# Standing norms, columns, gates and weight loads of a hybrid layer beside other stages

## The edit

- Modulation: the first norm's squares, sum, reciprocal, root and scaled halves are made between the pieces of the modulation; x is loaded after the second modulation piece, and the first raw FFN weights at the end of these loads.
- The second norm of the third block and the last recurrent columns move from windows of their own, or from behind the last keys, to the front of the third block's FFN window, with the second scan behind. Their token shift is a task of its own, behind the last keys.
- In the shifts the value columns come first, and turning the values and the norms of the keys (`Early`) stand beside them instead of in `Inputs`, which falls from 15 to 11 slots. GpSimd multiplies the keys by their factor.
- The gates become a task in front, after attention, with the third scan behind; it then loads the first 7 pieces of own weights. Its pieces have the size of before, and the own part starts at the merge.
- The scans' rates go from 0.9 each to 0.75, 1.9 and 0.9 front steps for each tick.

The diff, cut to its core:

```diff
 RW_TILES = 15
 T_K, T_V, T_W, T_A, T_G = 4, 8, 12, 13, 14
-STREAMS = T_G - T_K
+
+STREAM = [*range(T_V, T_W), *range(T_K, T_V), T_W, T_A]
+STREAMS = len(STREAM)
+V_STREAMS = T_W - T_V
 GROUPS = [(0, S_OT), (S_OT, S_OT + 4), (S_OT + 4, SLOTS)]
...
+                    load_x(sp, k, 0)
+            for n in range(FF_RAW):
+                weights.load(sp, n)
 
         @block.gpsimd
...
+            def scaled(kt):
+                act.wait_ge(xn_ready, kt + 1)
+                if kt >= 2:
+                    act.wait_ge(lo_ready, kt - 1)
+                for to in (h[:, kt % 2], hi[:, kt]):
+                    for a, n, v in first.segs:
+                        mm = act.activation(to[:, a:a + n], xn[:, kt, a:a + n], ACT.Identity, bias=k.mod[:, kt, v:v + 1],
+                                            scale=k.gain[:, 0, v, kt:kt + 1])
...
+            copy(0)
+            copy(1)
+            act.wait_ge(k.x_loaded, XB[0])
+            for kt in range(KT):
+                act.activation(squares[:, kt], x[:, kt], ACT.Square).then_inc(squared, 1)
+            copy(2)
+            act.wait_ge(inv_ready, 1)
+            act.activation(rstd[:], inv[:], ACT.Sqrt).then_inc(rstd_ready, 1)
+            copy(3)
+            act.wait_ge(gained, 2)
+            for i in range(SCALE_END, N):
+                n = KT // (N - SCALE_END)
+                for kt in range((i - SCALE_END) * n, (i - SCALE_END + 1) * n):
+                    scaled(kt)
+                copy(i)
+
...
+            piece(0)
+            piece(1)
+            turn(0)
+            piece(2)
+            turn(1)
+            for kt in range(KT):
+                pe.wait_ge(squared, kt + 1)
+                mm = pe.matmul(ps[:, 4, 0:first.tn], k.ones[:], squares[:, kt], start=kt == 0, stop=kt == KT - 1)
+            mm.then_inc(summed, 1)
+            turn(2)
+            piece(3)
+            turn(3)
+            piece(4)
+            piece(5)
+            turn(4)
+            turn(5)
 
         @block.vector
...
+class Early(Task):
+
+
+
+    length = 13
+
+    def __init__(self, k, inputs):
+        self.k, self.of, self.group = k, inputs, inputs.group
+
+    def act(self, act):
+        k, sem, of, group, g, n = self.k, self.k.sem, self.of, self.group, self.group.g, self.group.n
+
+        def token_values(c):
+            act.wait_ge(sem["vt_ready"], of.i0 + c + 1)
+            act.copy(group.v_tok[:, c], k.ps[:, 3 + c % 2].rearrange("p (t f) -> p t f", f=P)).then_inc(sem["vt_done"], 1)
+
+        yield from idle(V_STREAMS + 2)
+        for i in range(HP):
+            act.wait_ge(sem["shifted"], of.s0 + V_STREAMS + i + 1)
+            act.activation(group.alpha[:, i], group.kappa[:, i], ACT.Square, scale=of.par("k_k", i)).then_inc(
+                sem["sq_ready"], 1)
+            token_values(i)
+            yield
+        for c in range(HP, n):
+            token_values(c)
...
+            for hp in range(HP):
+                mm = pe.transpose(k.ps[:, 3 + c % 2, hp * P:(hp + 1) * P], group.beta[:, hp, c * CH:(c + 1) * CH], k.ident[:])
+            mm.then_inc(sem["vt_ready"], 1)
+
+        yield from idle(V_STREAMS + 1)
+        pe.wait_ge(sem["shifted"], of.s0 + V_STREAMS)
+        turned_values(0)
+        turned_values(1)
+        yield
+        for c in range(2, 5):
+            if c < n:
+                turned_values(c)
+            yield
+        yield
+        for hp in range(HP):
+            pe.wait_ge(sem["sq_ready"], HP * g + hp + 1)
+            for c in range(n):
+                at = 2 * (hp * n + c)
+                mm = pe.matmul(k.ps[:, 7, at:at + 2], group.alpha[:, hp, c * CH:(c + 1) * CH], k.same64[:, 0::HD],
+                               start=True, stop=True)
+        mm.then_inc(sem["kk_sum"], 1)
+        yield
+
...
+class Beside(Task):
+
+
+    def __init__(self, one, other, later):
+        self.one, self.other, self.later = one, other, later
+        self.length = max(one.length, later + other.length)
+
+    def rate(self, n):
+        return self.one.rate(n)
+
+    def both(self, one, other):
+        for n in range(self.length):
+            next(one, None)
+            if n >= self.later:
+                next(other, None)
+            yield
+
+    def pe(self, pe):
+        return self.both(self.one.pe(pe), self.other.pe(pe))
...
             columns.core, columns.par, columns.slots, columns.own_f, columns.own_b)
 
     def rate(self, n):
-        return 2 if n < 5 else 5 if n < 11 else 4
+        return 2 if n < 1 else 5 if n < 7 else 4
 
     def pool(self, pool):
         sem, g = self.k.sem, self.group.g
...
         pool.memset(self.slots(self.carry[:])[:, :, 0:1], 0.0).then_inc(sem["carry_ready"], 1)
-        yield from idle(12)
+        yield from idle(3)
+        for hp in range(HP):
+            pool.wait_ge(sem["kk_scaled"], self.b0 + self.nb * (hp + 1))
+            pool.wait_ge(sem["ka_ready"], HP * g + hp + 1)
+            pool.tensor_tensor(self.group.kappa[:, hp], self.group.kappa[:, hp], self.e[:, hp], ALU.mult).then_inc(
+                sem["kappa_ready"], 1)
+            yield
+        yield
+        pool.wait_ge(sem["kappa_ready"], HP * (g + 1))
         for hp in (0, 2):
             self.decayed(pool, hp)
             yield
...
         act.wait_ge(sem["shifted"], self.s0 + self.shifted_n)
-        for hp in range(HP):
-            act.activation(group.alpha[:, hp], group.kappa[:, hp], ACT.Square, scale=self.par("k_k", hp)).then_inc(
-                sem["sq_ready"], 1)
-        yield
-
-        def token_values(c):
...
             ee = self.e[:, hp]
             dve.wait_ge(sem["kk_scaled"], self.b0 + self.nb * (hp + 1))
             dve.wait_ge(sem["sig_ready"], 2 * (HP * g + hp + 1))
             dve.wait_ge(sem["ka_ready"], HP * g + hp + 1)
-            at = done(dve.tensor_tensor(group.kappa[:, hp], group.kappa[:, hp], ee, ALU.mult))
             done(dve.scalar_tensor_tensor(out=group.beta[:, hp], in0=group.alpha[:, hp], scalar=-1.0, in1=group.beta[:, hp],
                                           op0=ALU.mult, op1=ALU.mult))
-            wait(at)
+            dve.wait_ge(sem["kappa_ready"], HP * g + hp + 1)
             if self.own:
                 at = done(dve.tensor_tensor(group.bsum[:, hp], group.kappa[:, hp, self.own_f()],
                                             group.kappa[:, hp, self.own_b()][:, ::-1], ALU.add))
...
         self.length = SETTLE + self.ticks
 
     def rate(self, n):
-        return 3 if n < SETTLE else 0.9
+        return 3 if n < SETTLE else (0.75, 1.9, 0.9)[self.group.g]
 
     def now(self, n):
 
...
+class LastShift(Task):
+
+
+    length = STREAMS + 2
+
+    def __init__(self, k, columns):
...
+
+    def rate(self, n):
+        return 1
+
+    def scan_done(self, eng):
+        for p in PAIRS:
+            eng.wait_ge(self.k.scan_sem["st_ready"][p], GROUPS[1][1])
+
+    def act(self, act):
+        k, sem, cols = self.k, self.k.sem, self.cols
+        self.scan_done(act)
+        for i in range(STREAMS):
+            if i % LastColumns.HALF == 0:
+                act.wait_ge(sem["edges_done"], 2 + i // LastColumns.HALF)
+            mid, dst = k.rest[:, STREAM[i]:STREAM[i] + 1], cols.target(i)
+            act.activation(dst[:, cols.own_f()], cols.pad_own[:, i, 1:CH + 1], ACT.Identity, scale=mid)
+            act.activation(cols.others_of(i), cols.pad[:, i, :, 1:CH + 1], ACT.Identity, scale=mid).then_inc(
...
+class Gates(Task):
+
+
+
+    LEAD, EACH = 2, KT // 2
+    PK = KT // 2
+    COLS = 2 * D // BANK
...
+        for z in range(2):
+            load(z)
+        for part, buf in enumerate((self.own_hi, self.own_lo)):
+            sp.dma_start(buf[:].bitcast(F32), k.d_own[part]).then_inc(sem["own_loaded"], 16)
+        sp.dma_start(self.gate[:], k.d_bias_rows).then_inc(sem["own_loaded"], 16)
+        for t in range(self.length):
+            for z in self.split_now(t):
+                if z + 2 < self.PIECES:
+                    load(z + 2)
+            yield
+            if t == self.length - 2:
+                sp.wait_ge(sem["proj_lo"], self.z0 + self.PIECES)
+                sp.wait_ge(sem["proj_ready"], self.o0 + self.PIECES)
+                self.prefetch(sp)
+
+    def act(self, act):
+        k, sem = self.k, self.k.sem
+        for t in range(self.length):
+            for z in self.split_now(t):
+                if z >= 2:
+                    act.wait_ge(sem["proj_ready"], self.o0 + z - 1)
...
+            n, at = divmod(t - self.LEAD - 1, 2 * self.EACH)
+            if at == 0 and 0 < n:
+                act.wait_ge(sem["proj_evicted"], self.o0 + n)
+                act.activation(self.half(n - 1), self.half(n - 1), ACT.Sigmoid)
+            yield
+
+    def dve(self, dve):
+        k, sem = self.k, self.k.sem
+        for t in range(self.length):
+            for z in self.split_now(t):
+                dve.wait_ge(sem["proj_hi"], self.z0 + z + 1)
```

(152 more changed lines are left out.)

938 lines of the change are left out of this document (492 added, 446 removed).

## What the kernel has to compute

```python
def layer(x, xc, c):                       # one layer, x of the image, xc of the context
    mod = silu(c) @ w_ada + b_ada          # shift, scale and gate of each norm
    x = x + 0.5 * mod[2] * swiglu(modulated_norm(x, norm_ffn1, mod, 0), ffn1)
    p = modulated_norm(x, norm_mix, mod, 3) @ w_in      # q, k, v, recurrent columns, gates
    o_na = na_attention(q, k, v, kc, vc, rpb)
    feats = rwkv_prep(token_shift(p[..., OFF_RW:OFF_GATE], mu0, mu1), ...)
    #   kk = k * k_k, normalised; a = sigmoid(...); k_dir = k * (1 + (a - 1) * k_a)
    o_rw = rwkv_out(rwkv_bidir(feats))     # both directions, S_t from S_{t-1}
    g_na, g_rw = split(sigmoid(p[..., OFF_GATE:] + b_gate))
    x = x + mod[5] * ((g_na * (o_na @ p_na) + g_rw * (o_rw @ p_rw)) @ w_out)
    x = x + 0.5 * mod[8] * swiglu(modulated_norm(x, norm_ffn2, mod, 6), ffn2)
    return rmsnorm(x, norm_final)
```

## The kernel as it stood

| what | value |
|---|---|
| time, median of 3 runs | 2360.35 us (2357.82 to 2410.72) |
| profiled execution, its own time | 2355.38 us |
| its span, slowest core (6) | 2353.6 us |
| PE / DVE / ACT / POOL busy | 1948.0 / 1274.0 / 895.2 / 252.7 us |
| last attention matmul starts | 1976.4 us |

### One profiled run, no edit

How to read it: one execution, slowest core, us unless ns; L and a number is a source line. 1 busy time by engine, 2 the same in 40 slices (tenths; PEclk the granted TensorE clock), 3 DMA queues, 4 the chain that set the end, 5 groups by cost and what they waited for, 6 DMA issues and landing times. The chain is left out here.

```text
span 2353.6 us, 29164 instructions; the slowest of 8 cores (2326.0 to 2353.6 us)
## 1 busy us (share of the span) xinstructions
PE 1948.0 (83%) x11693; PEld 1688.0 (72%) x11693; DVE 1274.0 (54%) x1961; ACT 895.2 (38%) x1406; POOL 252.7 (11%) x243
## 2 busy tenths in 40 slices
PE   6399999998999888888997988896987488765787
PEld 3178888887898777788996877885885376653565
DVE  0277677754236954546337775554446544443675
ACT  1452222244325533336323643333344343223464
POOL 3220000001000211102004021101110110001000
PEclk9699999999999998999997989998988587677799
DMA  6446555624533211122534221121521010009783
GB/s 223 138 152 206 191 187 173 201 90 152 143 121 99 72 59 51 46 96 93 167 118 133 82 74 45 51 76 56 188 72 63 20 35 1 5 1 303 274 295 110
DMA packets 89174, 274.35 MB, mean 117 GB/s; under 512 B 7856, under 2 KB 36304, under 8 KB 81488
## 3 DMA queue, kind: packets, MB, share of 16 engines
q1 hardware_dynamic: 89040, 272.48, 35.7%
HBM read 262.07 MB, written 10.38 MB: 116 GB/s over the span
## 5 line engine op out<-in xcount | busy, mean ns | idle before, releaser
L221 PE MATMUL banks<-h_lo,ffn_w_hi 128*128 128x512 f32 (+2 forms) x1056 | 400.8, 380 | 29.7 <-DVE h_lo L474 29.7
L223 PE MATMUL banks<-h_hi,ffn_w_hi 128*128 128x512 f32 (+2 forms) x1056 | 385.6, 365 | 0.0
L222 PE MATMUL banks<-h_hi,ffn_w_lo 128*128 128x512 f32 (+2 forms) x1056 | 384.6, 364 | 0.0
L617 DVE TENSOR_TENSOR ffn_w_lo<-ffn_raw,ffn_w_hi 128x1024 fp32r<-128x1024 f32 x198 | 245.8, 1247 | 181.1 <-ACT ffn_w_hi L612 176.5
L612 ACT CAST ffn_w_hi<-ffn_raw 128x1024 fp32r<-128x1024 f32 x198 | 205.0, 1046 | 204.4 <-PE banks L223 193.8
L770 DVE SCALAR_TENSOR_TENSOR x_x<-banks,kept_gate,x_x 128x256 f32<-128x256 f32 (+2 forms) x352 | 181.5, 546 | 127.8 <-PE banks L223 127.7
L221 PEld LDWEIGHTS banks<-h_lo,ffn_w_hi 128*128 128x128 f32 x1056 | 205.2, 194 | 51.5 <-DVE h_lo L474 30.9
L221 PE MATMUL banks<-ffn_a_lo,ffn_w_hi 128*128 128x512 f32 (+2 forms) x528 | 204.9, 388 | 44.4 <-DVE x_x L770 16.0
L222 PEld LDWEIGHTS banks<-h_hi,ffn_w_lo 128*128 128x128 f32 x1056 | 204.9, 194 | 20.5 <-issue 2.4
L223 PEld LDWEIGHTS banks<-h_hi,ffn_w_hi 128*128 128x128 f32 x1056 | 204.1, 193 | 15.6
L2090 ACT CAST sc_guess<-banks 128x512 f16<-128x512 f32 x156 | 91.4, 588 | 293.6 <-PE banks L2264 239.8
(11 more groups left out here) (417 smaller groups left out, 3922.6 us busy)
## 6 DMA issues: line engine op xcount, KB each, us to landing
ffn_raw<-in_w_ffn_dram SPq DMA_DIRECT2D x198, 512.0 KB, 3.9
late_w<-in_w_ada_late_dram SPq DMA_DIRECT2D x64, 512.0 KB, 4.9
own_w_raw<-in_w_gu_dram SPq DMA_DIRECT2D x22, 1024.0 KB, 7.4
ada_ada_w<-in_w_ada_dram SPq DMA_DIRECT2D x6, 2048.0 KB, 8.9
own_w_raw<-in_w_down_dram SPq DMA_DIRECT2D x11, 1024.0 KB, 7.2
proj_raw<-in_w_rw_dram SPq DMA_DIRECT2D x20, 512.0 KB, 4.3
own_w_raw<-in_w_gate_dram SPq DMA_DIRECT2D x8, 1024.0 KB, 21.2
last_raw<-in_w_rw_dram SPq DMA_DIRECT2D x15, 512.0 KB, 4.2
```

The source lines that it names most:

```text
L221: pe.matmul(out, whi, alo, start=start, stop=False)
L222: pe.matmul(out, wlo, ahi, start=False, stop=False)
L223: return pe.matmul(out, whi, ahi, start=False, stop=stop)
L617: dve.tensor_tensor(self.lo[:, n % FF_RING], self.raw[:, n % FF_RAW], self.hi[:, n % FF_RING].bitcast(F32), ALU.subtract).then_inc(self.k. ...
```

## A guess before measuring

TensorE was taken to bound most of the kernel, busy 1948.0 of 2353.6 us. Taking off 38, 50 and 45 us (133) gave 2227; with 8 us lost to new collisions, 2235 us was predicted, range 2195 to 2285.

## Timing with the edit

Run time went down by 4.4%.

The changed kernel takes 2253.85 us (median of 4 runs, 2247.24 to 2259.5) and the kernel before 2359.09 us (median of 4): a ratio of 0.9558, 95% interval 0.9517 to 0.96, or 105 us less. Some runs had one half of the chip at a lower clock; they are left out of every ratio here.

The account below looks back on a forecast made before the run.

Parts of the forecast that it names:

- the start: From the modulation's last transpose to the first FFN matmul, 53 us of norm: norm moved between modulation loads, 38 us off.
- the middle: From 1589 to 1883 us: norm beside the second scan, inputs begun earlier, fewer falls of the clock, 50 us off.
- the end: From first gate load to first merge transpose, 69 us: gates moved into the third scan's stretch, 45 us off.
- the sum's: At the start: 53 us of norm, some 7 us for the delayed last piece, some 8 for late scaling, 38 off.
- What the forecast expected to stay: In the middle, at attention: inputs, though begun earlier against the keys, still outlast them by some slots.
- 7 for starting the own part: At the end: 7 us counted for starting the own part, within the 45 us taken off.
- the 17 allowed: Third scan's stretch: the gates' 96 matmuls and their splits lengthen it by 17 us; TensorE idles 16 to 20 of every 59.
- The allowance of 8 us for new collisions: Whole kernel: 8 us lost because the scans' chains share VectorE and ScalarE with more splits.
- The way to the other side: Gates' splits and new rates stall the in-order queues, both scans stretch by over 100 us, ending at 2370; slower 0.01.

## Afterwards

### Why the prediction was right, and which terms were off

The forecast was 2235 us, range 2195 to 2285, faster by over 2% with a chance of 0.94; measured are 2253.85 us against 2359.09. The main cause is the one it named: stages in which TensorE waited for a norm, for gate weights or for the inputs now have other work beside them. Idle TensorE fell from 406 to 329 us of the span with the number of matmuls unchanged, 77 of the 108 us; the rest is the same matmuls at a higher granted clock (0.916 for 0.899). Each placement taken back by itself lost a part: the first norm after the modulation 30 us of the lead at the end, the third block's norm and last columns in a window of their own 15, the gates in one of their own 13. (The lead is the time at which an instruction comes in the kernel before less that in the other, on the same core, median of the eight, one execution each.) The forecast took 125 us off and 105 came: the start, the middle and above all the end were taken too large, and that the total came within 20 us owes something to luck, as a gain of 19 us beside the first scan was not seen and made up for most of this.

**The start: 38 us said, 27 kept.** The first FFN matmul comes 37 us earlier from one slowest core to the other (82.49 us for 119.47), but 33 with the same core compared (median). Six more are lost at once. ScalarE has to take the SiLU of a late row of the context, whose load lands at 96 us on this core; the next norm's squares stand behind it in ScalarE's order, TensorE's next instruction waits for these squares, and the FFN matmuls behind that wait with it, 9.8 us on this core and 3.3 to 7.0 on the others. Before, ScalarE's wait for that row lay inside the first norm, where it was also paid. With only the first norm put back after the modulation, the lead was 3.1 us through the first FFN window instead of 27. The step that failed is the sum's: it stopped at the first matmul and did not follow the queue to the next wait.

**Beside the first scan: nothing said, 19 us came.** With all scans back at the old rate of 0.9 the kernel kept 10 of the 19, so about 9 are the rate's; by lengths it is 5 to 7: from the 69th to the 149th FFN weight split took 713.2 us then, 706.0 to 708.1 in the changed kernel and in three runs that change nothing there, and 725.8 in the kernel before. GpSimd's multiplication of the keys may be some 3 of the rest or nothing (with VectorE doing it again the lead was 2.8 us less there, which is within what runs of the same code differ by). The remainder was not taken apart; values turned during the shift and the four slots less of the inputs are what is left in the diff, and that is argued, not shown.

**The middle: 50 us said, 42 came, and it takes two parts of the change together.** The forecast put it down to the norm having the second scan beside it and to fewer falls of the clock. From the 149th split to attention TensorE's idle time did fall from 127 to 97 us, and the same 3310 matmuls kept it busy 14 us less. But the norm has the scan beside it only because of the rate. With the old rate of 0.9 and every task at its new place, 28 of the 42 us went, and TensorE waited 18.8 us in one piece for the first last-column weights, where the changed kernel waits 1.8: the scan had run out before the norm began, and the idle time there was 113 us. With the new rate but the norm and columns in a window of their own, the same wait was 18.9 us and the way to attention some 15 us longer. What the forecast expected to stay did stay: 19.0 us at attention behind the inputs (33.2 before). A wait of 11.0 us for the turned values is new.

**The end: 45 us said, 20 came.** Two terms were mis-sized. The gap after the scan shrank by 52 us instead of 62 (69 less 7 for starting the own part; from the scan's end to the merge it still takes 17 us, 71 before), and the scan's stretch grew by 31 us and not by the 17 allowed. The forecast weighed the matmuls against TensorE's idle time. With only 24 of the gates' 96 matmuls left and everything else in place, the stretch still took 257.2 us, 4.1 less than 261.3, where it was 229.0 without the gates; other runs with all 96 took 256.6 to 261.6. So on balance the matmuls add little, though the clock was lower without them (0.745 for 0.77), which may hide some 12 us of theirs. What the trace shows on the scan's chain are eight weight pieces, each 1.91 us on ScalarE and then 2.29 on VectorE, 33.6 us in sum, against the 32.3 us by which the stretch grew. That the two are so near is partly chance: on core 0, 26 of the 31 us came after the last attention matmul, where the pieces stand, the other 4 beside attention at a lower clock (0.77 for 0.82), and four sums (0.68 us on VectorE) and four sigmoids (0.63 us on ScalarE) stand in the same queues. No run left the splits out, so that they are most of it is argued from the trace, not shown. The changed kernel's row by tile:

```profile
L2837 ACT CAST gates_w_hi<-gates_raw x8: 1897/1914/1932, 1902.3 to 1982.4; 128x2048 fp32r<-128x2048 f32 x8
L2849 DVE TENSOR_TENSOR gates_w_lo<-gates_raw,gates_w_hi x8: 2284/2292/2293, 1904.2 to 1987.4; 128x2048 fp32r<-128x2048 f32 x8
...
  ACT gates_w_hi L2837: 12.5, 4
```

and one split in the timeline of DVE:

```profile
1925.21 2.29 DVE L2849 TENSOR_TENSOR gates_w_lo<-gates_raw,gates_w_hi 128x2048 fp32r<-128x2048 f32 x1 [2.26 <-ACT gates_w_hi L2837]
1927.42 0.68 DVE L1921 TENSOR_TENSOR sc_inverse<-kept_ident,banks 128x512 fp32r<-128x512 f32 x1
```

with PE at that moment:

```profile
1928.15 0.39 PE L2002 MATMUL banks<-sc_inverse_t,sc_inverse 128*128 128x256 f32 x1 [1.70 <-DVE sc_inverse L1921]
```

VectorE first waits 2.26 us for ScalarE's half, then works 2.29 us on its own, and only then comes the scan's inverse, for which TensorE has been waiting 1.70 us. VectorE stood idle in this way for 12.5 us before four of the eight splits, 5.4 of them before the first, where ScalarE itself had waited 4.5 us for the load. The Trainium skill's page PSUM — Partial Sum Buffer, section Engine vs sequencer instructions, says that the queues of ScalarE, VectorE and GpSimd are strictly first in, first out; the trace agrees, as the scan's inverse on VectorE started 2.2 us after the split that stood ahead of it, though TensorE waited for it. Standing beside the scan was still the better place: with the gates in a window of their own behind it, only 5 us of the 20 were left, although the scan's stretch was back at 229.8 us.

The allowance of 8 us for new collisions was right in kind and too small: the scan's stretch alone went 14 us over the 17 allowed for it, and the start lost 6. The way to the other side, both scans stretched by over 100 us, was off in size and in effect: the third stretched by 31. The second went from 168 to 232 us on core 6, but by its new rate, and with the norm and last columns in front of it this gained time.

### What to carry to other kernels

A gap is filled only by work that is still there when the gap comes: place and pace are one change, and a rate that lets a long chain run out early undoes the placement (28 us here). What goes beside a chain of small dependent steps is paid in the queues that the chain passes through, and not only on the engine with idle time: here the sum of the ScalarE and VectorE instructions put between its steps (33.6 us) came nearer to what the stretch grew by (32.3) than the weighing of the matmuls did (17). And when a first instruction moves earlier, follow its queue to the next wait before the gain is counted.

### What was not expected of the hardware

- Leaving out 72 matmuls of 512 columns in a stretch of 260 us changed it by 0.5 us on core 0 and by 4.1 in the median of the cores, and the granted clock read 0.74 instead of 0.77 on core 0: what the missing work saved, the slower clock of the rest took back at least in part.
- VectorE beside GpSimd: multiplications of two 128x640 operands took 0.81 us alone and 2.15 when GpSimd ran the same kind (1.53 to 2.11 there). Timelines of the changed kernel, in order of time:

```profile
1756.99 2.15 DVE L1507 TENSOR_TENSOR g_kappa<-g_kappa,in_sums_e 128x640 f32<-128x640 f32 x1
1759.06 0.81 DVE L1508 TENSOR_TENSOR g_alpha<-g_alpha,in_sums_log_w 128x640 f32<-128x640 f32 x1
```

  GpSimd's last one ended at 1758.46 us. So giving half of such products to GpSimd saves nothing while both run: VectorE took 11.2 us for its six here, and twelve at 0.81 us would be 9.7, an estimate from these rows. The Trainium skill's page SBUF — State Buffer, section Who interferes with whom, says that a VectorE instruction with two SBUF inputs contends with GpSimd's reads; the trace agrees, 0.81 against 2.15 us.
